# Order of the squares' products, the first state product and the inverse's level 2 in a chunked RWKV-7 slot on 8 cores

## The edit

In each slot the squares' products ("kk") move from ahead of `fill(2)` to behind it, and the first state product ("s0") comes right after them; the q product of level 2 follows it. VectorE takes the rates from kk after `hook(2)`, then the state, then masks the level. The ring's order has s0 ahead of q2.

```diff
@@ slot_steps
              ("x00", c), ("x01", c), ("kk", e),
-             ("q2", i), ("s0", c), ("u2", i), ("y1", c), ("q4", i), ("x10", c), ("x11", c), ("u4", i), ("q8", i),
+             ("s0", c), ("q2", i), ("u2", i), ("y1", c), ("q4", i), ("x10", c), ("x11", c), ("u4", i), ("q8", i),
@@ VectorE
                 for p in range(1, NP):
                     scan(p)
                 tick()
-                if has_e:
-                    ring.wait_filled(v, ("kk", s))
-                    r3 = rho[:, e % 3]
-                    ring.drained(v.tensor_scalar(r3, ring[("kk", s)][:, 0:NH], 1e-24, -2.0, ALU.max, MUL), ("kk", s))
-                    ring.wait_drained(v, ("kk", s))
-                    v.reciprocal(r3, r3).then_inc(rho_ready, 1)
                 hook(2)
                 tick()
+                def take_rates():
+                    if has_e:
+                        ring.wait_filled(v, ("kk", s))
+                        r3 = rho[:, e % 3]
+                        ring.drained(v.tensor_scalar(r3, ring[("kk", s)][:, 0:NH], 1e-24, -2.0, ALU.max, MUL), ("kk", s))
+                        ring.wait_drained(v, ("kk", s))
+                        v.reciprocal(r3, r3).then_inc(rho_ready, 1)
...
-                level_q(2)
+                take_rates()
                 if has_c:
                     take_state(0)
+                level_q(2)
                 tick()
                 hook(3)
@@ TensorE
                 fill(1)
                 if has_c:
                     form_x(0)
+                fill(2)
                 if has_e:
                     pe.wait_ge(sq_ready, e + 1)
                     ring.before_fill(pe, ("kk", s))
...
                     ring.filled(last, ("kk", s))
-                fill(2)
-                level_q(2)
                 if has_c:
                     form_state(0)
+                level_q(2)
                 fill(3)
                 level_u(2)
```

## The computation

```python
def wkv7_scan(r, w, k, v, kk, a):
    def step(state, inp):
        r_t, w_t, k_t, v_t, kk_t, a_t = inp
        sa = jnp.einsum('bhvk,bhk->bhv', state, -kk_t)
        state = (state * w_t[:, :, None, :]
                 + sa[..., None] * (kk_t * a_t)[:, :, None, :]
                 + v_t[..., None] * k_t[:, :, None, :])
        y = jnp.einsum('bhvk,bhk->bhv', state, r_t)
        return state, y
...
        kk = split_heads(k * k_k[l]).astype(jnp.float32)
        kk = kk * lax.rsqrt(jnp.maximum(jnp.sum(kk * kk, axis=-1, keepdims=True), 1e-24))
...
        o = wkv7_scan(rh, split_heads(decay), kh, vh, kk, split_heads(a))
```

## Baseline

| | |
|---|---|
| time, median of 3 | 1501.25 us (1490.95 to 1507.9) |
| span of the profiled execution (core 0, the slowest) | 1489.4 us |
| spans of the eight cores | 1473.0 to 1489.4 us |
| TensorE busy | 1264.3 us (85%) |
| VectorE busy | 892.0 us (60%) |
| ScalarE busy | 748.2 us (50%) |
| GpSimd busy | 633.6 us (43%) |
| DMA, mean | 61 GB/s |

### One profiled run, no edit

The page is one execution under the profiler, slowest core; times in us unless marked ns, Lnnn a source line. Parts: engine busy times, 40 slices in busy tenths (PEclk is TensorE's granted clock), DMA queues, the critical chain, the costliest instruction groups (busy, mean ns, idle before and its releaser), DMA issues. The chain is left out here.

```text
span 1489.4 us, 69213 instructions; the slowest of 8 cores (1473.0 to 1489.4 us)
## 1 busy us (share of the span) xinstructions
PE 1264.3 (85%) x31034; PEld 1141.0 (77%) x31034; DVE 892.0 (60%) x1981; ACT 748.2 (50%) x1718; POOL 633.6 (43%) x913
## 2 busy tenths in 40 slices
PE   4587771699999999999999999999999999747957
PEld 4577751698888888888888888888888888636646
DVE  1699966256665665766656675665756656523273
ACT  3222334466666566665556665566666556311151
POOL 1365633374545545364554545545354534201040
PEclk9798885799999999999999999999999999657579
DMA  7411143401101011010111101011010112239111
GB/s 155 100 57 57 55 130 91 137 17 46 60 5 60 4 61 35 29 61 4 60 31 33 60 4 60 4 61 32 33 60 4 50 50 61 81 91 311 58 71 57
DMA packets 59815, 90.72 MB, mean 61 GB/s; under 512 B 34144, under 2 KB 37216, under 8 KB 57472
## 3 DMA queue, kind: packets, MB, share of 16 engines
q1 hardware_dynamic: 59520, 86.28, 18.6%
HBM read 72.62 MB, written 13.65 MB: 58 GB/s over the span
## 5 line engine op out<-in xcount | busy, mean ns | idle before, releaser
L1357 PE MATMUL b_pj<-b_x_hi,b_w_hi 128*128 128x256 f32 x1152 | 340.1, 295 | 38.9 <-POOL b_x_lo L1036 33.1
L1357 PE MATMUL b_pj<-b_x_lo,b_w_hi 128*128 128x256 f32 x1152 | 340.1, 295 | 0.3 <-issue 0.3
L1357 PE MATMUL b_pj<-b_x_hi,b_w_lo 128*128 128x256 f32 x1152 | 339.7, 295 | 0.0
L1357 PEld LDWEIGHTS b_pj<-b_x_hi,b_w_hi 128*128 128x128 f32 x1152 | 221.6, 192 | 44.6 <-POOL b_x_lo L1036 33.3
L1357 PEld LDWEIGHTS b_pj<-b_x_hi,b_w_lo 128*128 128x128 f32 x1152 | 221.6, 192 | 5.1 <-issue 0.4
L1357 PEld LDWEIGHTS b_pj<-b_x_lo,b_w_hi 128*128 128x128 f32 x1152 | 221.6, 192 | 4.7
L871 ACT ACTIVATE b_keep<-b_raw,b_mu 128x256 f32<-128x256 f32 x144 | 73.2, 508 | 281.2 <-DVE b_raw L1150 280.0
L1029 POOL COPY b_carry<-b_raw 128x1 f32<-128x1 f32 x144 | 35.3, 245 | 289.0 <-ACT b_raw L872 288.6
L593 PE MATMUL a_pj<-a_x_hi,a_w_hi 128*128 128x272 f32 x320 | 102.8, 321 | 47.9 <-DVE a_raw L547 27.4
L1150 DVE TENSOR_TENSOR b_raw<-b_pj,b_rs 128x256 f32<-128x256 f32 x144 | 60.2, 418 | 125.8 <-PE b_pj L1357 119.4
L1065 POOL TENSOR_TENSOR b_k_mod<-b_k_mod,b_mix 128x512 f32<-128x512 f32 x32 | 40.8, 1274 | 172.6 <-DVE b_log_W L1211 169.4
(11 more groups left out here) (213 smaller groups left out, 3051.8 us busy)
## 6 DMA issues: line engine op xcount, KB each, us to landing
b_xT<-in_xT_seen SPq DMA_DIRECT2D x16, 1024.0 KB, 5.0
b_xT<-in_x_seen SPq DMA_DIRECT2D x16, 1024.0 KB, 5.2
a_w<-in_w_units SPq DMA_DIRECT2D x20, 512.0 KB, 3.7
out_w<-in_w_out SPq DMA_DIRECT2D x8, 512.0 KB, 13.4
b_mix<-in_w_prefix SPq DMA_DIRECT2D x5, 576.0 KB, 11.4
a_xT<-in_xT_own SPq DMA_DIRECT2D x4, 544.0 KB, 10.1
a_x<-in_x_own SPq DMA_DIRECT2D x1, 2048.0 KB, 14.7
own_mix<-a_mix SPq DMA_DIRECT2D x8, 256.0 KB, 2.3
```

What stands on the lines that cost most here:

```text
L1357: last = pe.matmul(pj[g % 2][:], w[:, kb, cs], x[:, m % 2, kb], start=kb == 0 and n == 0, stop=kb == KB - 1 and n == 2)
```

## Measured

Run time went up by 2.7%.

The changed kernel takes 1539.4 us (median; 1536.38 to 1546.74), the kernel before 1498.21 us (1490.95 to 1507.9): slower by the factor 1.0272, 95% interval 1.0221 to 1.0323. The forecast was 1504 us, range 1489 to 1514.

What follows compares the result with a forecast made beforehand. The prediction took TensorE, busy 763.6 of 800 us, to bound the state phase. From 1501.25 us it took 9 for the vanished state wait and added 12 for the mask wait: about 1504 us, range 1489 to 1514.

Steps and rivals of the forecast that it cites:

- TensorE sets the time in these slots: State phase: TensorE is busy 763.6 of 800 us at clock 1.00, so only its idle time can be won.
- The second y product's wait for the state: At the second y product: 0.7 us more room should end TensorE's wait, at most 10.6 us, about 9.
- The wait for b_B_K: TensorE's 7.9 us of waiting for ScalarE's copy stay, moved from the state product to the q product.
- The later squares: Squares' products issued later cost nothing: ScalarE needs them only with the exponential, over 1 us on.
- the mask behind the state: Ahead of the u product: VectorE masks late, so TensorE waits in 31 slots, 12 us in all.
- First failed step: Wait before the u product: VectorE needs 2.0 to 2.8 us against 1.9; 0.1 to 0.9 us, mean about 0.4.
- Second failed step: Whole kernel: 9 us of waiting goes and 12 us comes, a wait moved between products, about 1504 us.
- strongest counter-case: State multiply takes 1.02 us, mask just in time, 9 us kept plus some U waits: 1488 us; over 1% faster 0.07.

## Afterwards

### Why the prediction was wrong

**The cause.** The change costs 41 us (1498.21 to 1539.4 us). The new order of VectorE, state before mask, makes TensorE idle ahead of the level-2 u product. The new order of the banks puts the wait for ScalarE's copy b_B_K ahead of the level-2 q product. In that place both bring TensorE's clock down as well. Over the same work in the state slots, mean of eight cores, TensorE's idle time rose from 41.5 to 61.3 us. Its busy time for the same products rose from 853.6 to 876.9 us, at a mean clock of 0.955 and not 0.989. With the mask ahead of the state again the kernel took 1519.75 us. With that and the copy b_B_K made sooner, so that the q product doesn't wait for its bank, it took 1496.24 us, level with before. The copy made sooner by itself gave 1541.0 us. So with these two waits dealt with nothing of the loss is left, about half each in this order of undoing them, though TensorE's products and the banks stayed in their new order. That is the main cause: in every second slot the two make up some 1.5 us of idle time, which costs itself and then TensorE's clock.

**What was right.** TensorE sets the time in these slots. The second y product's wait for the state did vanish. The wait for b_B_K did move to the q product and nearly kept its size (8.0 us, 7.3 before, mean of eight cores). The later squares were free, as said: moved alone they gave 1498.75 us. And the mask behind the state did give a wait ahead of the u product.

**First failed step: the size of that wait.** The u product's wait for VectorE's mask was put at 0.1 to 0.9 us, mean 0.4, 12 us in all. It measured 22.7 us (mean of eight cores), mostly 0.84 us in one slot of a pair and 0.63 us in the other: mostly inside what was allowed for one slot, but in its upper half. The spans of VectorE's work were as taken from the trace before. Its start was not. The forecast let it start up to 0.3 us behind the state product. In one slot of core 0 it started at 743.56 us where the product had ended by 742.30, 1.3 us late: a unit of the projection, a step of the square root of 0.94 us and the rates stand ahead of the state in its program. In the same slot of the kernel before, VectorE had been idle for 0.26 us when the state product ended, as the q product and the wait for b_B_K came ahead of it.

**Second failed step, the larger one: "a wait moved from one product to the next".** The forecast counted a wait by its own length, and took the move of the b_B_K wait as free. TensorE's clock made both wrong. In 62 of 188 slots of the changed kernel (eight cores) the granted clock fell to 0.50 (1.2 GHz) around these waits, in the kernel before in 4 of 200. In one slot TensorE was busy 1.16 and 1.37 of 2 us in two stretches in a row, and then the clock was 0.50 for some 10 us. The busy time that this added is 23 of the 43 us that the state slots lost. What shows that the clock answers to idle time here: with six products of no use to the result put where TensorE had idled ahead of the u product, the clock was back at 0.984, and the state slots took 919.6 and not 938.2 us. The Trainium skill, "TensorE: Matmul & The Clock Gate", section "A second HAM failure mode: psum-queue depth-cycling", tells of a kernel whose clock oscillates between its two levels because TensorE idles briefly and often between groups of products. This trace agrees: no wait in the slot of 742 to 746 us was over 0.84 us, and the clock fell to 0.50.

**What the strongest counter-case missed.** It was a way to be faster (1488 us). The way to be much slower, the clock, stood in no term. The clock of 1.00 over 800 us in the kernel before was read as a given and not as something that the order keeps up.

**What stays open.** The sum of the idle time doesn't decide it. With the old order of products and only a wait ahead of the u product added, idle time was 14.6 us above before and the clock stayed at 0.985 (1516.59 us, the idle time and little else). Two things differ there from the changed kernel, and no run parts them.

One is how the idle time is shared out. Between the squares' products and the second y product the run with the added wait idled about 1.0 us in nearly every slot, and in those slots the clock never fell. The changed kernel idled 1.4 us or more in 89 of 188 slots, and the clock fell in 56 of them; in the other 99, most at 0.85 us, it fell in 6. With b_B_K copied sooner and the mask still late, one wait of 1.54 us in every second slot did the same (61 of 95, and 1 of the other 95).

The other is what stands around the wait. The new order puts the squares', the state and the q products side by side with no fill between. With the mask ahead of the state again, 48 slots had 0.8 to 0.95 us of idle time with the longest wait in that row of short products, ahead of the q product, and the clock fell in 16 of them. With b_B_K copied sooner, where as much idle time stood behind the fill, ahead of the u product, it fell in none of 93. That speaks for the place, but no run changed the spacing of the products under the waits of the change. The row of short products alone does little: with the squares alone moved they stand side by side too, and the clock was 0.984 and the time that of before (1498.75 us).

Nor was the kernel before run with the copy sooner. It waits 7.3 us for b_B_K, so some of what that edit gave back may be a gain of its own.

### What to carry to other kernels

When TensorE is as busy as here (764 of 800 us at full clock), ask of each reordering in which slots its idle time will stand and beside what, not only how long it is: here, with the mask first, 9 us of waiting for one buffer ahead of the q product cost 20 us of the state slots. To put work on another engine "first", take from the trace when that engine is free at that point, with all that its program has ahead, in every kind of slot. And where a ring hands out buffers in program order, a swap of two steps also swaps whose buffer they wait for.

### What the hardware showed that was not expected

Waits of 0.84 and 0.63 us within 3.5 us were followed by some 10 us at a granted clock of 0.50. In that time a fill product took 0.41 us and not 0.28 us, and the u product 1.14 us and not 0.77 us. More work made the kernel faster: some 22 us of useless products in TensorE's idle time shortened the state slots by 18.6 us and the kernel from 1539.4 to 1528.17 us in the median. The ratios' intervals overlap for the slowest core, but the mean over the eight cores fell from 1524.3 to 1531.1 us to 1510.3 to 1514.1 us, four executions each, with no overlap.
